# Weights stored block by block, attention begun on its last tiles, and lambda's product moved behind the spectrum stage

### Which function is being tuned?

```
def even_mixer(h, ...):                       # layer 0
    hy_u, hy_g, q, k, v, df_g = jnp.split(h @ w_in, EV_SPLITS, axis=-1)   # w_in: 1024 x 4096
    u = short_conv(hy_u, conv_w, conv_b)
    z, g1, g2 = jnp.split(u, 3, axis=-1)
    for o, g in enumerate((g1, g2)):
        z = g * bidir_long_conv(z, filt[:, o, 0], filt[:, o, 1], skip[o])  # by rfft, product, irfft
    y_a = z * jax.nn.silu(hy_g)
    o = diff_attention(q, k, v, lam)          # softmax(q1 k1) - lam * softmax(q2 k2), times v
    o = rms_norm(o, subln_g) * (1.0 - lam_init)
    y_b = o.reshape(...) * jax.nn.silu(df_g)
    return jnp.concatenate([y_a, y_b], axis=-1) @ w_out, (new_k, new_v)

def odd_mixer(h, ...):                        # layer 1
    q, k, v, g = jnp.split(h @ w_in, OD_SPLITS, axis=-1)                   # w_in: 1024 x 2560
    q = rms_norm(q, q_g); k = rms_norm(k, k_g)
    o = gqa_attention(q, k, v)
    return (o * jax.nn.silu(g)) @ w_out, (new_k, new_v)

# every layer, for prompts and for latents:
shift, scale, gate = split(silu(cond) @ w_mod[l] + b_mod[l])               # w_mod[l]: 1024 x 3072
x = x + gate * mixer(rms_norm(x) * (1 + scale) + shift)
# at the end one RMS norm; new keys and values are outputs too
```

### Which lines change?

1. The host lays the weights out in blocks. Each load's 128 partitions had eight pieces of 256 (or 512) f32 values, with a stride of a whole row between them; now a partition's values of a block lie in one piece. Sizes, casts, buffers and order of the loads are as before. The output weights are stored in blocks of 512 columns, and narrower loads take a part of these.
2. The prompts' attention: TensorE's first scores wait for the last query tile and the last key tile of the projection, not for the end of the projection on all engines; the first product with the values waits for that end. ScalarE's point of that end is noted ahead of `first_exp`.
3. Lambda's product on TensorE (a matmul that spreads one value over 128 partitions) and VectorE's copy of it stand behind the spectrum stage of the first group, not ahead of it.

```
--- before.py
+++ after.py
@@ -134,11 +134,12 @@
     d_cgv = din("cgv", [PAST, 256])
     d_vecA = din("vecA", [128, 128])
     d_vecB = din("vecB", [128, 128])
-    d_wmod = din("w_mod", [2, D, 3 * D])
-    d_evin = din("ev_w_in", [D, 4096])
-    d_evout = din("ev_w_out", [D, D])
-    d_odin = din("od_w_in", [D, 2560])
-    d_odout = din("od_w_out", [D, D])
+    d_wmod = din("w_mod_first", [4, 128, 8, 512])
+    d_wlate = din("w_mod_late", [16, 128, 8, 256])
+    d_evin = din("ev_w_in", [16, 128, 8, 256])
+    d_evout = din("ev_w_out", [2, 128, 8, 512])
+    d_odin = din("od_w_in", [10, 128, 8, 256])
+    d_odout = din("od_w_out", [2, 128, 8, 512])
     d_w1 = din("hy_w1", [33, 64])
     d_w2 = din("hy_w2", [64, 64])
     d_w3 = din("hy_w3", [64, 2048])
@@ -1172,12 +1173,16 @@
                 def att(g, l):
                     a = ATT[g, l]
                     tag = a.tag
-                    ends(pe, (g, l, "proj"))
+                    pe.wait_ge("proj_act" if l == 0 else "proj_dve",
+                               (g, 0, "q", 3, 1, "bf") if l == 0 else (g, 1, "q", 7, 1, "out"))
+                    pe.wait_ge("proj_dve", (g, l, "k", 1 - l, 7, "kT"))
                     opened = set()
                     for what, i, stage in a.walk_units():
                         if what == "S":
                             scores(a, i)
                         elif what == "V":
+                            if not opened:
+                                ends(pe, (g, l, "proj"))
                             for u, slot, e, col, kt, kv, first, last in a.values[i]:
                                 b, c = a.place(slot)
                                 pe.wait_ge("att_act", (tag, "E", e))
@@ -1254,9 +1259,9 @@
                     front_p()
                 for g in groups:
                     conv(g)
+                    (fft_s if g == "S" else fft_p)(g)
                     if g == groups[0]:
                         lam()
-                    (fft_s if g == "S" else fft_p)(g)
                     proj(g, 0)
                     if g == "S":
                         gate(g, 0)
@@ -1313,35 +1318,31 @@
                 pool = Line(gp, marks)
                 fills = [0]
 
-                def fill(w2d, c0):
+                def fill(blocks, blk):
                     n = fills[0]
                     fills[0] += 1
                     if w_before(n) is not None:
                         pool.wait_noted(("wuse", w_before(n)))
                     elif role == "latents" and n == 3:
                         ends(pool, ("S", 0, "filt"))
-                    gp.dma_start(out=w_of[W_BUFFER[n]][:], in_=w2d[:, c0:c0 + 256].rearrange("(kk p) c -> p kk c", p=128)
-                                 ).then_inc(*done(f"wb{W_BUFFER[n]}", n, 16))
+                    gp.dma_start(out=w_of[W_BUFFER[n]][:], in_=blocks[blk]).then_inc(*done(f"wb{W_BUFFER[n]}", n, 16))
 
                 def mod_fill(j):
                     if j >= nmw:
                         pool.wait_ge("mod_pe", LATE_MOD[j - nmw])
                     elif role == "latents":
                         pool.wait_ge("filt_pe" if j == 0 else "filt_dve", ("tap", 1, 0 if j == 0 else 7))
-                    l, b = LATE_MOD[j]
-                    gp.dma_start(out=modw[j % nmw], in_=d_wmod[l][:, b * 256:b * 256 + 256].rearrange(
-                        "(kk p) c -> p kk c", p=128)).then_inc(*done(f"mw{j % nmw}", j, 16))
+                    gp.dma_start(out=modw[j % nmw], in_=d_wlate[j]).then_inc(*done(f"mw{j % nmw}", j, 16))
 
                 def first_fill(f):
                     if role == "latents" and f >= 2:
                         pool.wait_ge("mod_pe", (0, 2 * (f - 2)))
-                    gp.dma_start(out=first_w[f], in_=d_wmod[0][:, f * 512:f * 512 + 512].rearrange(
-                        "(kk p) c -> p kk c", p=128)).then_inc(*done(f"mb{f}", "all", 16))
+                    gp.dma_start(out=first_w[f], in_=d_wmod[f]).then_inc(*done(f"mb{f}", "all", 16))
 
                 def out_fill(g, l, j):
                     c0, n, w = out_w(g, l)[j]
-                    gp.dma_start(out=w, in_=(d_evout if l == 0 else d_odout)[:, c0:c0 + n].rearrange(
-                        "(kk p) c -> p kk c", p=128)).then_inc(*done(f"wo{j}", (g, l), 16))
+                    gp.dma_start(out=w, in_=(d_evout if l == 0 else d_odout)[
+                        c0 // 512][:, :, c0 % 512:c0 % 512 + n]).then_inc(*done(f"wo{j}", (g, l), 16))
 
                 def scaled_tiles(g, l):
 
@@ -1389,7 +1390,7 @@
                                         pool.wait_ge(f"kout{q}", ("P", 0))
                                     scaled_tiles(g, l)
                                     ends(pool, ("P", 0, "att"), ("P", 0, "wout"))
-                                fill(d_evin, blk * 256)
+                                fill(d_evin, blk)
                                 if g == "S" and blk % 2 == 1:
                                     mod_fill(blk // 2)
                             if g != "S":
@@ -1402,7 +1403,7 @@
                                 cached_keys(0)
                                 for j in range(4, 7):
                                     mod_fill(j)
-                        base = 2048 if l == 0 else 0
+                        base = 8 if l == 0 else 0
                         for blk in range(8 if l == 0 else 10):
                             if l == 0 and blk == 2 and g != "S":
                                 for j in range(2, 8):
@@ -1430,7 +1431,7 @@
                                 col = ((0, 6, 1, 7, 2, 4, 3, 5), (0, 5, 1, 2, 3, 4, 6, 7, 8, 9))[l][blk]
                             else:
                                 col = (0, 1, 2, 6, 3, 4, 7, 5)[blk] if l == 0 else blk
-                            fill(d_evin if l == 0 else d_odin, base + col * 256)
+                            fill(d_evin if l == 0 else d_odin, base + col)
                         if g == "S" or l == 0:
                             pool.wait_noted(((g, l, "proj"), "pe"))
                         if g == "S":
@@ -1899,8 +1900,8 @@
                             kout[i] = key
                             ki += 1
                     late.flush()
+                    marks.note(((g, l, "proj"), "act"), "proj_act")
                     ac.activation(first_exp[:], epsc[:], AF.Exp).then_inc(*done("proj_act"))
-                    marks.note(((g, l, "proj"), "act"), "proj_act")
 
                 def exps(a, i):
                     act.wait_ge("att_pe", (a.tag, "S", i))
@@ -2021,6 +2022,8 @@
                     ve.tensor_scalar(subg[:], vB[:, 19:20],
                                      (1.0 - LAM_INIT0) * (1.0 if role == "prompts" else 128.0 ** 0.5), None,
                                      ALU.mult).then_inc(*done("set_dve", "subg"))
+
+                def neg_lam():
                     dve.wait_ge("set_pe", "lam")
                     ve.tensor_copy(neglam[:], pb[3][:, 0:1]).then_inc(*done("set_dve", "neglam"))
 
@@ -2689,6 +2692,8 @@
                     if g == groups[0]:
                         lam()
                     (fft_s if g == "S" else fft_p)(g)
+                    if g == groups[0]:
+                        neg_lam()
                     if g == "Q":
                         mod_finish(1)
                     if g != "S":
@@ -2838,9 +2843,13 @@
     vecB[20:28] = -np.linspace(0.0, 1.0, LS, dtype=np.float32)[even_odd].reshape(8, 128)
     vecB[28:30] = -np.linspace(0.0, 1.0, LP, dtype=np.float32).reshape(2, 128)
     consts = _core_consts()
+
+    blocks = lambda w, n: np.ascontiguousarray(w.reshape(8, 128, -1, n).transpose(2, 1, 0, 3))
     shared = {
-        "w_mod": I["w_mod"], "ev_w_in": I["ev_w_in"][0], "ev_w_out": I["ev_w_out"][0],
-        "od_w_in": I["od_w_in"][0], "od_w_out": I["od_w_out"][0],
+        "w_mod_first": blocks(I["w_mod"][0][:, 0:2048], 512),
+        "w_mod_late": np.concatenate([blocks(I["w_mod"][0][:, 2048:], 256), blocks(I["w_mod"][1], 256)]),
+        "ev_w_in": blocks(I["ev_w_in"][0], 256), "ev_w_out": blocks(I["ev_w_out"][0], 512),
+        "od_w_in": blocks(I["od_w_in"][0], 256), "od_w_out": blocks(I["od_w_out"][0], 512),
         "hy_w1": I["hy_w1"][0], "hy_w2": I["hy_w2"][0], "hy_w3": I["hy_w3"][0],
         "hy_skip": I["hy_skip"][0], "final_g": I["final_g"], "df_lambda": I["df_lambda"][0].reshape(1, 256),
         "gq_k_g": I["gq_k_g"][0], "vecB": vecB,
```

### Where does the old version spend its time?

The page is one execution under the profiler, slowest core; times in us unless marked ns, Lnnn a source line. Parts: engine busy times, 40 slices in busy tenths (PEclk is TensorE's granted clock), DMA queues, the critical chain, the costliest instruction groups (busy, mean ns, idle before and its releaser), DMA issues.

```text
span 813.8 us, 14617 instructions; the slowest of 8 cores (748.9 to 813.8 us)
## 1 busy us (share of the span) xinstructions
PE 700.7 (86%) x4852; PEld 403.9 (50%) x4852; DVE 484.0 (59%) x926; ACT 440.8 (54%) x932; POOL 138.4 (17%) x108
## 2 busy tenths in 40 slices
PE   2389998988878988999997879889897999998893
PEld 0244443465555654444575656644644654563551
DVE  4834766763359866759853378753642673453585
ACT  2525586522267755554522468469645548944552
POOL 3000100110042411201210134202005421010000
PEclk9999999999978999999998959999999999999997
DMA  8995973779662008846888360049754006477022
GB/s 190 242 149 122 195 100 41 91 96 164 124 130 34 2 1 104 104 52 79 104 130 143 97 99 2 1 56 157 139 95 53 2 1 81 73 140 229 1 105 106
DMA packets 102363, 77.98 MB, mean 96 GB/s; under 512 B 3753, under 2 KB 97611, under 8 KB 102284
## 3 DMA queue, kind: packets, MB, share of 16 engines
q0 software_dynamic: 82240, 45.88, 44.8%
q1 hardware_dynamic: 20044, 31.10, 11.2%
HBM read 101.87 MB, written 20.97 MB: 151 GB/s over the span
## 4 chain that ended last, share of the span: by engine, by line
PE 59%; DVE 15%; ACT 12%; issue 7%; DMA 6%; DVEq 0%; SPq 0%; ACTq 0%; POOLq 0%
PE pball L877 13%; PE pball L1009 12%; PE pball L1230 11%; PE pball L1100 7%; DVE sb_region L2268 4%; PE pball L1186 3%; ACT sb_region L1827 3%; PE pball L709 2%; ACT sb_region L1830 2%; DVE sb_region L2271 2%; PE pball L1132 2%; DMA ndk<-sb_ring 2%; DMA sb_wbuf<-ev_w_in 2%; ACT sb_region L1864 2%; PE pball L1141 1%
## 5 line engine op out<-in xcount | busy, mean ns | idle before, releaser
L1908 ACT ACTIVATE sb_region<-pball 128x1024 bf16<-128x1024 f32 x64 | 63.4, 1017 | 38.7 <-PE pball L1132 38.7
L1009 PE MATMUL pball<-sb_region,sb_wbuf 128*128 128x512 bf16 x320 | 75.3, 385 | 4.6 <-DMA sb_wbuf<-ev_w_in 4.6
L1009 PE MATMUL pball<-sb_hT,sb_wbuf 128*128 128x512 bf16 x320 | 75.0, 384 | 4.2 <-DMA sb_wbuf<-ev_w_in 2.7
L1898 ACT COPY sb_ring<-pball 128x256 f32<-128x256 f32 x80 | 29.7, 373 | 59.2 <-PE pball L1100 20.3
L2181 DVE SCALAR_TENSOR_TENSOR sb_region<-sb_region,sb_vA 128x1024 f32<-128x1024 f32 x24 | 30.8, 1285 | 35.6 <-ACT sb_region L1758 35.6
L1230 PE MATMUL pball<-sb_wide,sb_ybuf 128*128 128x256 bf16 (+1 forms) x256 | 49.6, 340 | 1.2 <-DVE sb_ybuf L2589 0.9
L1009 PEld LDWEIGHTS pball<-sb_region,sb_wbuf 128*128 128x128 bf16 x320 | 30.7, 98 | 39.6 <-issue 6.7
L1009 PEld LDWEIGHTS pball<-sb_hT,sb_wbuf 128*128 128x128 bf16 x320 | 30.7, 99 | 39.5 <-issue 6.7
L1186 PE MATMUL pball<-sb_region 128*128 128x130 bf16 x512 | 39.8, 237 | 10.8 <-DVE sb_ring L2558 10.3
L2268 DVE TENSOR_TENSOR sb_region<-sb_region,sb_spec 128x1024 bf16<-128x1024 bf16 x64 | 40.0, 686 | 13.9 <-ACT sb_region L1807 11.6
L1702 ACT ACTIVATE sb_ring<-sb_x 128x1024 bf16<-128x1024 f32 (+1 forms) x32 | 33.2, 1036 | 23.8 <-DVE sb_x L2628 18.6
(11 more groups left out here) (214 smaller groups left out, 1529.7 us busy)
## 6 DMA issues: line engine op xcount, KB each, us to landing
sb_wbuf<-ev_w_in POOLq DMA_DIRECT2D x20, 512.0 KB, 9.6
sb_x<-xp SPq DMA_DIRECT2D x16, 512.0 KB, 8.5
y_p<-sb_x SPq DMA_DIRECT2D x16, 512.0 KB, 5.1
sb_wbuf<-od_w_in POOLq DMA_DIRECT2D x14, 512.0 KB, 7.8
sb_ring<-ev_w_in POOLq DMA_DIRECT2D x12, 512.0 KB, 8.4
sb_x<-w_mod POOLq DMA_DIRECT2D x4, 1024.0 KB, 32.4
sb_modw<-w_mod POOLq DMA_DIRECT2D x8, 512.0 KB, 6.6
sb_ring<-w_mod POOLq DMA_DIRECT2D x8, 512.0 KB, 6.8
```

What stands on the lines that cost most here:

```text
L1009: mm = te.matmul(pb[b], wb[:, kc, c2 * 128:(c2 + 1) * 128], HT(*a.tag)[:, kc, tb * 512:(tb + 1) * 512], start=(kc == 0), stop=(kc == 7))
L1908: ac.activation(E[i % 8], pball[:, b * 512:(b + 2) * 512], AF.Exp, scale=a.scale).then_inc(*done("att_act", (a.tag, "E", i)))
```

### How long did it take before?

| | |
|---|---|
| time, median of 3 runs | 814.86 us (813.74 to 817.43) |
| profiled execution, its own time | 815.19 us |
| span of its slowest core (core 3) | 813.8 us |
| prompt cores / latent cores | 811.8 to 813.8 us / 748.9 to 754.4 us |
| busy: TensorE, VectorE, ScalarE, GpSimd | 86%, 59%, 54%, 17% |
| chain that ended last | PE 59%, DVE 15%, ACT 12%, issue 7%, DMA 6% |
| hardware DMA queue | 20,044 packets, 31.10 MB, 11.2% of 16 engines |
| y_p store, 512 KB, contiguous | 5.1 us to landing (median of 16) |
| 0 to 57 us (front) | DMA engines full, 195 GB/s; TensorE busy 24.0 us |
| 57 to 118 us (conv of P) | TensorE busy 60.5 us of 61.0 |

### Did it help?

Change in run time: +1.0%.

The change made the kernel slower by about 1%: 823.02 us (821.50 to 826.07) against 814.30 us (813.48 to 817.43, four executions), a ratio of 1.0105 with a 95% interval of 1.0065 to 1.0144. The profiled execution took 821.50 us, the span of its slowest core is 820.2 us. The latents' cores stay at 751.6 to 757.8 us and set nothing.

The account below looks back on a forecast made before the run. TensorE, busy for 86% of the slowest (prompt) cores' span, was taken as the bound, so only its waits could go. Terms of 6 + 2.5 + 2 + 3 + 1.4 + 1 = 16 us, taken as 13 us, gave 802 us, range 791 to 811 us.

Parts of the forecast that it names:

- the front: First 57 us of the kernel: led by VectorE and the filters, gaining no more than 1 us, though its DMA is full.
- The rival I named: Small output stores queue behind long weight packets, landings double, each projection stalls 3 to 5 us: 823 us; slower, chance 0.04.
- The rest: Gains outside the first 57 us: 6 us weight waits, 2.5 clock, 2 output stores, 3 attention start, 1.4 lambda's product.
- Landings of ev_w_in: Loads of ev_w_in blocks: a block's landing falls from 9.6 us to about 5.5 us.
- TensorE's waits for it: TensorE's 7.3 us of waits, in two places, for a block of ev_w_in: lose about 6 us.
- The load on the DMA engines: Software queue of weight loads, 44.8% of sixteen engines' span: packets eight times longer cut it to less than half.
- waits behind the output stores: TensorE's waits behind the output stores, 3.2 us by the cast that follows them: lose perhaps 2 us.
- The early attention and lambda's product: Attention start: exponentials earlier by 0.74 us, four times, so 3 us; moving lambda's product behind the spectrum stage: 1.4 us.
- Clock: Matmuls after a wait for ev_w_in run slowly at a low granted clock; shorter waits give back another 2.5 us.

### Why was the prediction wrong?

**The main cause.** Eight weight loads are issued at the start, while small inputs (1 to 256 KB) and the eight tiles of prompts wait on the other DMA queue. The new layout made their packets eight times longer, and while both queues have work the DMA engines share themselves between the queues packet by packet. From 12 to 30 us the two queues moved 379 and 380 packets (1,246 and 1,248 before), each of the weights' now 0.635 us long instead of 0.107 us; the other queue got 0.33 MB through instead of 3.73 MB. The first prompt tile was worked on at 38.2 us instead of 19.7 us, and the first conv started at 76.55 us instead of 57.05 us. These 19.5 us outweigh all that the change gains later. With the early loads alone put back to small packets the kernel took 804.62 us, with the long packets kept but held until the prompt tiles had landed 806.09 us, beside 816.85 us for the kernel before on that chip and 828.48 us with the new layout alone. With the early loads in packets half as long it took 817.19 us, beside 818.29 us for the kernel before on another chip, and the first conv started at 72.68 us. The Trainium skill, page "DMA: Bandwidth & Descriptors", section "Queues, rings and completion order", states the rule: each DMA engine goes round the queues that have work, changing only at the end of a packet. By that rule, the trace agrees, with 379 packets against 380; that a packet of the page is the same thing as a packet of the profile no run here shows.

**The step that failed: the front.** I said that the first 57 us are led by VectorE and the filters and gain no more than 1 us, and took the full DMA engines there for harmless. The front lost 19.5 us. It was led by VectorE only because the tiles were early enough, and that by little: ScalarE already waited 3.0 us there for prompt tiles. With the engines full for 57 us, a longer packet of one queue had to be paid for by the other, and the other held what TensorE, VectorE and ScalarE wait for. I looked at the total of work and not at how it is shared: the engines moved 11.69 MB before 60 us in the old layout and 11.85 MB in the new, nearly the same, in another order.

**The rival I named had the mechanism, but the wrong place.** I said that small stores of the outputs could queue behind long weight packets, their landings double, and the time be 823 us. It is 823.02 us, but not by that, and that the two numbers meet is luck. The stores of new keys of layer 0 land in 5.3 us (median), 5.0 us before, and those of y_p in 3.5 us, 5.1 us before. Behind the front the core's 16 DMA engines are busy for 42% of the time in the mean, 53% before. It was the inputs that queued, not the outputs, at the one place where both queues were full.

**The rest came near in its sum, but not in all its parts.** Behind the front the span became 13.1 us shorter; I had counted 15 us for it, before taking a part off. With the early loads alone put back to small packets the whole change gained 12.2 us, where I had taken 13 us. The layout alone gives 8.5 us behind the front by the traces, about 10.5 us by the medians of one chip, and I had 10.5 us. Landings of ev_w_in fell from 9.6 to 7.1 us and not to 5.5 us, and TensorE's waits for it from 7.3 to 2.9 us, 4.4 us less and not 6 us. The load on the DMA engines fell from 44.8% to 32.8% of 16 engines' span, by about a quarter and not to less than half: I had argued from the other queue, whose packets of 1,552 bytes took about as long as those of the weights with 558, but a packet of the weights grew from 71 ns to 270 ns (32.8% of 16 x 820.2 us, divided by 15,936).

The 2 us that I had for waits behind the output stores did not come. TensorE's waits for the cast that follows them were 2.4 to 4.0 us on the four prompt cores and are 3.0 to 4.3 us; ScalarE's waits for the stores of new keys of layer 0 were 15.5 us on the slowest core and are 17.4 us.

The early attention and lambda's product alone gained 5.1 us, for which I had 3 and 1.4 us. As I had counted, the first exponentials of the attentions no longer wait for the scores (0.74 to 0.83 us, four times). Of TensorE's own waits there, 9.3 us for `first_exp` and 4.5 us for the exponentials before, 9.4 us for the exponentials are left, and some of the 4.4 us gained is lost at the next wait: those for a small result of VectorE (sb_small) behind the scores grew from 1.3 to 3.9 us.

**Clock.** I had 2.5 us for it, and it may be the largest part. In the whole kernel TensorE is busy for 689.7 us after and 700.7 us before with the same 4,852 matmuls, and the mean granted clock of the slowest core is 0.973 and 0.953. From the first conv to the end, in the mean of the four prompt cores (the traces were not taken side by side):

| kernel | TensorE busy | TensorE not busy |
|---|---|---|
| before | 673.4 us | 82.5 us |
| the change | 664.7 us | 77.2 us |
| the layout alone | 669.3 us | 77.5 us |
| early attention and lambda's product alone | 668.4 us | 83.1 us |

I had counted on 12.4 us less of waits and 2.5 us less of busy time; it was 5.3 us less without work and 8.7 us less of busy time. So the near sum is in part luck. Which wait gives back which part of the busy time, and how much of the gain comes by the clock and how much by an earlier ScalarE, stays open.

### What carries over to other kernels?

When the DMA engines are full and two queues have work, longer packets in one queue take the bandwidth from the other, whatever the total gains: here 3.73 MB in 18 us became 0.33 MB. So look at what waits in the other queue before calling a fuller layout free. Keep the long packets, but issue what is needed first and hold the bulk back by a semaphore until it has landed, or leave the loads of that one stretch in small pieces: here these gave 0.9859 and 0.9845 of the time before, where the same layout without either gave 1.0105.

### What did the runs show of the hardware?

In the stretch from 12 to 30 us, with packets of the weights of 0.107 to 0.635 us, the two queues' packet counts on the slowest core were equal to within 1% in four kernels (1,246 and 1,248; 1,133 and 1,134; 559 and 563; 379 and 380), and to within 2% in the two others in which both queues had work (1,156 and 1,152; 352 and 347). Of the 24 traces of prompt cores of these six kernels one is further apart, 1,278 and 1,176 in the kernel before. The counts mostly follow each other in slices of 2 us as well, in which a DMA engine has two or three packets of each queue (after the change 29 and 30 from 18 to 20 us, 47 and 48 from 28 to 30 us). The sharing goes by packets and not by bytes or time.

A weights' packet with f32 read and bf16 written took 0.107 us for about 1.0 KB as it arrives (1.26 MB divided by 1,246), 0.409 us for 3.8 KB (2.14 MB by 559) and 0.635 us for 7.4 KB (2.82 MB by 379). So in the front 7.4 times the bytes take 5.9 times as long, and the engines gain little by it while they are full.
